# Start of a two-layer decoder step: page loads of the first half sequence wait for both weight tiles and are split over two queues

## The chip, the cores and the metric

The kernel runs on one core of one Trainium2 chip. The metric is the device time of one execution in microseconds (us). Engines go by these names: PE is TensorE, DVE is VectorE, ACT is ScalarE, POOL is GpSimd, SP is SyncE, which here only issues transfers. A transfer started by SP or ACT goes through that engine's hardware queue, one started by POOL through a software queue; all queues feed the same 16 DMA engines.

## The reference

One inference step of two layers, for a prompt of 512 tokens and 8 sample sequences of 8 new tokens that share the weights (576 tokens of width 1024).

```python
# layer 0: conv_mixer
h = x @ w_in + b_in                    # 1024 -> 3 x 2048
a, gl, z = jnp.split(h, 3, axis=-1)
u = a * jax.nn.sigmoid(gl)
up = jnp.concatenate([state, u], axis=1)          # 30 earlier rows
y = depthwise conv of up, 31 taps, + dw_b         # then layer norm
y = jax.nn.silu(y) * jax.nn.silu(z)
x = layer_norm(ALPHA * x + y @ w_out)
...
# layer 1: sparse attention; its compressed keys and values of the cached past
past = cache_kv_l[page_table]          # 8 sequences x 16 pages of 128 tokens
chunks = kseq.reshape(B, nchunk, 16, N_KV, HEAD_DIM)
parts = jnp.einsum("bcsgd,jsdh->jbcgh", chunks, w1r)
h = einsum(pe, w1) + b1 + parts[0] + parts[1] (shifted by one chunk)
kc, vc = silu(h) @ w2                  # one set for keys, one for values
```

The compression of the cached pages depends on no token of this step, so the kernel computes it inside layer 0.

## The kernel before

All data lie in one large SBUF tensor, `arena`, so most rows of the profile read `arena<-...`; the eight PSUM banks are `bank`. There is no scheduler: each engine has its program in source order, and counting semaphores join them.

**Opening.** ACT issues five loads of x (`L803`). PE transposes them (`L384`), DVE and ACT copy the result out. SP issues, in this order: the page table (`s_pg`), `load_mixer(0)` (two transfers of 512 KB, the gl and the a columns of the weights of channel tile 0, semaphore `wi_in[0]`), seven small parameter transfers (`L513` to `L518`, 37 rows of 2048 numbers and 34 short ones, all on semaphore `s_aux`), `load_state(0)`, `load_mixer(1)`, `load_compressor(0)` (1 MB of `cmp_w1`, `wc_in[0]`), `load_state(1)`, the three pieces of `cmp_w2`, and `load_compressor(1)`. POOL writes constants and then issues page loads.

**Stage A.** `UNITS_A` = 18 units u of 8 steps q. In unit u, PE computes the products of channel tile u (`mixer(u, q)`, `L1438`, one of 8 parts per step: steps 0 to 3 the gl half, steps 4 to 7 the a half). From unit 2 on PE also turns and compresses "half sequence" u - 2 (`turn_chunk`, `L1481`, and `compress`, `L1510`). Half sequence cu is sequence cu // 2 with its keys (even cu) or values (odd cu). Its 16 pages lie in buffer `xc[:, cu % 2]`, page n in partitions 8n to 8n + 7. ACT regroups them (`regroup`, `L827`) once they have landed. In unit 0, between steps 3 and 4, stands `turn_parameters()` (`L1429`, `L1431`), which waits for all seven parameter transfers. DVE gates channel tile ct (`L1086` to `L1091`, the last increments `a_free`) and then runs its 31 taps (`L1103` to `L1122`).

**Waits between the engines.** `mixer(u, 0)` waits for `wi_in[u % 2]`. `mixer(u, 4)` waits for `a_free` >= u, which DVE gives when it starts channel tile u - 1. DVE's tile ct waits for `a_ps` >= ct + 1, the end of PE's unit ct. SP's loop over u waits for `a_ps` >= u + 1, loads mixer tile u + 2 and state u + 2, stores states, and from u = 2 on loads half of the pages of half sequence u (`load_chunks`, `L501`); at u = 0 it loads those of half sequence 1. At u = 2 it also starts two copies from DRAM to DRAM, of 1.4 and 8 MB (`L551`, `L553`).

**POOL.** For each half sequence POOL issues page loads (`L726`, semaphore `xq_in`): pages 8 to 15, and for half sequence 0 all 16. After half sequences 0 and 1 it computes `bias_terms(0)` and `bias_terms(1)` (`L711` to `L716`), which wait for `wc_in` and for the turned parameters.

Of the kernel before, what the change touches and what calls it, by code (L numbers as in the profile page):

```python
# [29 lines left out]
NPG = PAST // PAGE  # L30
# [66 lines left out]
def build_program(nc, x_prompt, x_sample, state_conv, cache_kv, cache_win, page_table,  # L97
# [4 lines left out]
    with ctx:  # L102
        def sem(name):
            return ctx.enter_context(nc.semaphore(name))
# [142 lines left out]
        s_pg = sem("s_pg")  # L247
        xc_in = [sem(f"xc_in{c}") for c in range(2)]
        xq_in = [sem(f"xq_in{c}") for c in range(2)]
# [7 lines left out]
        wi_in = [sem(f"wi_in{c}") for c in range(2)]  # L257
# [219 lines left out]
        def _(sp):  # L477
# [9 lines left out]
            def load_state(ct):  # L487
                c = ct % 2
                sp.dma_start(st[0:120, c], state_conv[0].rearrange("(h b) t n -> (b t) h n", h=2)[:, :, ct * P:(ct + 1) * P]
                             ).then_inc(st_in[c], 16)  # L490
# [29 lines left out]
            def load_compressor(s):  # L520
                sp.dma_start(wc[:, s].rearrange("p j q h -> p (j q) h"),
                             cmp_w1[0, s].rearrange("(q e) d h -> (e d) q h", e=2)).then_inc(wc_in[s], 16)
# [2 lines left out]
            load_mixer(1)  # L525
            load_compressor(0)
            load_state(1)
            for g in range(2):
                sp.dma_start(w2pad[:, g, g * HD:(g + 1) * HD], cmp_w2[0, 0]).then_inc(s_w2, 16)
            sp.dma_start(w2v, cmp_w2[0, 1]).then_inc(s_w2, 16)  # L530
            load_compressor(1)
            sp.wait_ge(s_pg, 16)
            for u in range(CT):

                sp.wait_ge(a_ps, u + 1)
# [153 lines left out]
        def _(pool):  # L689
# [16 lines left out]
            def bias_terms(s):  # L706

                w = cbw[:, s]
                pool.wait_ge(wc_in[s], 16)
                pool.wait_ge(s_aev, 3)  # L710
                ch.link(pool.tensor_tensor(  # L711
                    w, wc[:, s].rearrange("p j q h -> p (j q) h"),
                    auxT[:, s * 16:(s + 1) * 16].rearrange("p (n o) -> p n o", o=1).broadcast_to([P, 16, P]), ALU.mult))
                for n in (8, 4, 2):
                    ch.link(pool.tensor_tensor(w[:, 0:n], w[:, 0:n], w[:, n:2 * n], ALU.add))
                pool.tensor_tensor(w[:, 0], w[:, 0], w[:, 1], ALU.add).then_inc(cb_sum, 1)  # L716

            pool.wait_ge(s_pg, 16)
            for cu in range(2 * NB):
                b, s = divmod(cu, 2)  # L720
                if cu >= 2:

                    pool.wait_ge(rg_ready, (cu - 1) * STEPS)
                for n in range(NPG // 2 if cu else 0, NPG):
                    pg = pool.value_load(pages[0:1, b * NPG + n:b * NPG + n + 1], min_val=0, max_val=cache_kv.shape[1] - 1)
                    pool.dma_start(xc[n * 8:n * 8 + 8, cu % 2],  # L726
                                   cache_kv[0, bass.ds(pg, 1)].rearrange("o (c s) k g d -> (o c) s (k g d)", s=STR)[:, :, s * 256:(s + 1) * 256]
                                   ).then_inc(xq_in[cu % 2], 16)
                if cu < 2:
                    bias_terms(cu)  # L730
# [70 lines left out]
        def _(act):  # L801
# [16 lines left out]
            def regroup(k):  # L818
                cu, q = divmod(k, STEPS)
                if q == 0:  # L820
                    if cu:
                        act.wait_ge(xc_in[cu % 2], (cu // 2 + cu % 2) * 128)
                    act.wait_ge(xq_in[cu % 2], (cu // 2 + 2 - cu % 2) * 128)
                if k >= 2:

                    act.wait_ge(turn_ps, TURN["chunk", (k - 2) // STEPS, (k - 2) % STEPS] + 1)
                act.copy(rg[:, k % 2].rearrange("p g (e d) -> p g e d", e=2),  # L827
                         xc[:, cu % 2, 2 * q:2 * q + 2].rearrange("p e (g d) -> p g e d", g=NKV)).then_inc(rg_ready, 1)
# [65 lines left out]
            for u in range(UNITS_A):  # L894
                for q in range(STEPS):
                    if u < CT and q == 4:
                        gate_sigmoid(u)
                    if u >= CT and q in (0, 4) and u + q > CT:
                        gate_silu((u - CT) * 2 + q // 4 - 1)
                    if u == LEAD and q == 0:  # L900
                        regroup(0)
                        regroup(1)
                    if u >= LEAD:
                        k = (u - LEAD) * STEPS + q
                        chunk_out(u - LEAD, q)
                        if k + 2 < 2 * NB * STEPS:
                            regroup(k + 2)
                    if u > LEAD and q == 0:
                        hidden(u - LEAD - 1)
                    if u > LEAD and q == 3:  # L910
                        compressed_out(u - LEAD - 1)
                    if 2 <= u < CT + 2 and q == 4:
                        squared(u - 2)
                    if 1 <= u <= CT and q == 5:
                        tail_out(u - 1)
                    if u < CT and q == 6:
                        state_out_of(u)
# [30 lines left out]
            with act.Fori(0, 2) as it:  # L948
                for t in range(TT):
                    n = ROWS[t]  # L950
# [12 lines left out]
            for t in range(TT):  # L963
                n = ROWS[t]
# [28 lines left out]
            for gp in range(2):  # L993
                with act.Fori(0, 2) as it:
                    g0 = it * 32 + gp * 64
                    for u in range(33):
                        if u < 32:
                            n = (UNITS[u][1] + 1) * P
# [5 lines left out]
                        if u >= 1:  # L1004
                            v = u - 1
                            n = (UNITS[v][1] + 1) * P
# [414 lines left out]
        def _(pe):  # L1421
# [340 lines left out]
            def step(b, c, scores=True, output=True):  # L1762
# [9 lines left out]
                def turn_weights(n):  # L1772

                    if n:
                        copied_out(n - 1)
                    pe.wait_ge(e_scl, b * 2 - (1 if n < 2 else 0))
                    for t, (col, rows, _) in enumerate(groups[n]):
                        last = pe.transpose(bank[7][0:rows, t * P:(t + 1) * P], p[:, col:col + rows], ident)
                    last.then_inc(e_pp, 1)

                def weigh(n):
                    copied_out(n)
                    if n == 0:
                        pe.wait_ge(c_stage, b)
                        pe.wait_ge(v_in[s2], (b - 1 - s2) * 24 + 48)
                        pe.wait_ge(vp_in[s2], (b - 1 - s2) * 128 + 256)

                        pe.wait_ge(e_oz, b * 4 - 3)
                    for t, (_, rows, v) in enumerate(groups[n]):
                        for g in range(2):  # L1790
                            rhs = pt[0:rows, n % 4, t * P:(t + 1) * P].rearrange("p (q g m) -> p g q m", q=TS, g=2)[:, g]
                            last = pe.matmul(bank[5 + g][:, 0:64].rearrange("p (q m) -> p q m", q=TS), v[:, g * P:(g + 1) * P], rhs,  # L1792
                                             start=n == 0 and t == 0, stop=n == 6)
                    if n == 6:
                        last.then_inc(e_pv, 1)
# [104 lines left out]
```

## Time and profile before

| | us |
|---|---|
| median of 3 runs | 1754.58 (1753.44 to 1756.29) |
| the profiled execution's own time | 1753.04 |
| its span on the core | 1751.1 |
| PE busy in the span | 1607.4 (92%) |
| DVE busy | 887.6 (51%) |
| ACT busy | 497.0 (28%) |
| POOL busy | 209.0 (12%) |

The span is from the first to the last instruction that the profiler saw; the own time of the same execution is 1.9 us longer. Times inside the trace count from the start of the span. Page rows name a place by line number, engine and operation; `SPq`, `POOLq` and `DVEq` are the sequencers of those engines, which issue transfers and handle waits.

### The profile page before, as it was taken

To read this page: it belongs to the slowest core of one execution; us is meant where nothing else is said; L and a number is where in the kernel's file an instruction comes from. 1 tells how busy PE (TensorE), PEld (TensorE's weight loads), DVE (VectorE), ACT (ScalarE), POOL (GpSimd) and SP (SyncE) were. 2 spreads that over 40 slices of the span, in tenths; PEclk is the share of its full clock that TensorE was granted. 3 is DMA by queue.
4 is the path that set the end of the run, shared out by engine and by line. 5 is a ranking of instruction groups with operands and counts; after the bars stand their busy time and mean duration, and the time that the engine had idled before them with its cause. 6 is when DMAs were issued, how large, how long until landed. Compare 5 with 4: busy or idle time off the path is not lost.

```text
span 1751.1 us, 24457 instructions
## 1 busy us (share of the span) xinstructions
PE 1607.4 (92%) x7181; PEld 1067.9 (61%) x7181; DVE 887.6 (51%) x1948; ACT 497.0 (28%) x1081; POOL 209.0 (12%) x354
## 2 busy tenths in 40 slices
PE   4889299999999998999989999997999979999897
PEld 3656166666666666753443366376787847777753
DVE  0699278878878823220440010017777754454325
ACT  0234044443434432120000000023666632333200
POOL 2511111111121200000000000002000023232100
PEclk9999699999999998999989999988999999999879
DMA  9755656676658509211002256103000045554501
GB/s 144 147 89 200 160 84 87 96 105 101 92 95 112 90 5 293 73 49 36 12 7 60 65 152 128 33 3 100 1 1 2 1 147 176 175 183 143 142 36 42
DMA packets 172647, 160.55 MB, mean 92 GB/s; under 512 B 55670, under 2 KB 150265, under 8 KB 172345
## 3 DMA queue, kind: packets, MB, share of 16 engines
q1 hardware_dynamic: 153654, 118.74, 30.2%
q0 software_dynamic: 17024, 34.69, 10.0%
q10 hardware_dynamic: 1864, 5.90, 1.0%
q8 instruction: 44, 0.72, 0.2%
q14 instruction: 61, 0.50, 0.1%
HBM read 152.41 MB, written 16.38 MB: 96 GB/s over the span
## 4 chain that ended last, share of the span: by engine, by line
PE 83%; DVE 5%; SPq 4%; DMA 4%; issue 2%; ACT 1%; POOLq 0%; POOL 0%; DVEq 0%; ACTq 0%
PE bank L1438 19%; PE bank L1510 11%; PE bank L402 9%; PE bank L1792 5%; PE bank L1727 4%; PE bank L1751 4%; PE bank L1626 4%; PE bank L1582 3%; PE bank L1870 3%; PE bank L1599 3%; PE bank L1836 3%; PE bank L1481 3%; DMA arena<-in_cmp_b_dram 2%; PE bank L1741 2%; SPq L484 2%
## 5 line engine op out<-in xcount | busy, mean ns | idle before, releaser
L1438 PE MATMUL bank<-arena 128*128 128x288 f32 x1536 | 404.5, 414 | 23.2 <-DMA arena<-in_conv_w_in_dram 16.6
L1438 PEld LDWEIGHTS bank<-arena 128*128 128x128 f32 x1536 | 287.4, 194 | 94.1 <-issue 12.4
L1108 DVE SCALAR_TENSOR_TENSOR arena<-arena 128x512 f32<-128x512 f32 x464 | 322.8, 763 | 0.0
L1510 PE MATMUL bank<-arena 128*128 128x508 f32 x512 | 238.9, 589 | 0.0
L402 PE MATMUL bank<-arena 128*128 128x512 f32 (+2 forms) x400 | 167.3, 565 | 3.3 <-DVE arena L1185 1.1
L816 ACT COPY arena<-bank 128x512 f32<-128x512 f32 x128 | 74.8, 585 | 288.5 <-PE bank L1481 288.5
L1510 PEld LDWEIGHTS bank<-arena 128*128 128x128 f32 x512 | 97.3, 190 | 74.5 <-issue 61.3
L726 POOL DMA_DIRECT2D arena<-in_cache_kv_dram x136 | 81.4, 599 | 455.8 <-issue 455.8
L402 PEld LDWEIGHTS bank<-arena 128*128 128x128 f32 (+1 forms) x400 | 73.3, 208 | 79.6 <-issue 73.7
L1481 PEld LDWEIGHTS bank<-arena 128*128 128x128 f32 x512 | 64.0, 142 | 90.6 <-issue 56.2
L1481 PE MATMUL bank<-arena 128*128 128x128 f32 x512 | 77.4, 274 | 32.4 <-ACT arena L844 32.4
L1792 PE MATMUL bank<-arena 128*128 128x64 f32 (+2 forms) x736 | 101.9, 295 | 3.9 <-DMA arena<-in_cache_kv_dram 3.9
L1792 PEld LDWEIGHTS bank<-arena 128*128 128x128 f32 (+2 forms) x736 | 98.0, 212 | 7.6 <-issue 6.0
L1727 PE MATMUL bank<-arena 128*128 128x128 f32 (+3 forms) x256 | 99.3, 476 | 1.6 <-DVE arena L1250 1.6
L827 ACT COPY arena<-arena 128x512 f32<-128x512 f32 x128 | 79.6, 623 | 42.1 <-DMA arena<-in_cache_kv_dram 42.1
L1751 PE MATMUL bank<-arena 128*128 128x64 f32 x640 | 86.6, 268 | 0.0
L794 POOL DMA_DIRECT2D arena<-in_cache_kv_dram x128 | 72.4, 566 | 98.1 <-issue 98.1
L1751 PEld LDWEIGHTS bank<-arena 128*128 128x128 f32 x640 | 82.4, 194 | 2.5 <-issue 0.4
L1002 ACT ACTIVATE arena<-bank,arena 128x128 f32<-128x128 f32 (+3 forms) x128 | 67.7, 529 | 48.3 <-DVE arena L1288 44.8
L1836 PE MATMUL bank<-arena 128*128 128x512 f32 x160 | 77.6, 609 | 0.0
L451 DVE SCALAR_TENSOR_TENSOR arena<-arena,bank 128x512 f32<-128x512 f32 x16 | 11.0, 685 | 128.5 <-PE bank L1582 57.7
L746 POOL MEMSET arena<- 128x1024 f32 x1 | 1.0, 951 | 577.4 <-ACT arena L980 577.4
(228 smaller groups left out, 1925.8 us busy)
## 6 DMA issues: line engine op xcount, KB each, us to landing
arena<-in_cache_kv_dram POOLq DMA_DIRECT2D x264, 128.0 KB, 4.5
arena<-in_cache_kv_dram SPq DMA_DIRECT2D x248, 128.0 KB, 2.6
arena<-in_conv_w_in_dram SPq DMA_DIRECT2D x48, 512.0 KB, 9.6
arena<-in_nsa_w_in_dram SPq DMA_DIRECT2D x64, 128.0 KB, 2.3
arena<-in_cache_win_dram SPq DMA_DIRECT2D x16, 512.0 KB, 4.6
out_dram<-in_cache_win_dram SPq DMA_DIRECT2D x1, 8064.0 KB
arena<-in_nsa_w_in_dram SPq DMA_DIRECT2D x24, 256.0 KB, 2.6
arena<-in_conv_w_out_dram SPq DMA_DIRECT2D x2, 2048.0 KB, 8.6
```

The lines of the kernel that those rows point to most:

```text
L402: ins = pe.matmul(bank[t][0:r, 0:width], lhs(k, t), slot, start=first, stop=last_k)
L726: pool.dma_start(xc[n * 8:n * 8 + 8, cu % 2], cache_kv[0, bass.ds(pg, 1)].rearrange("o (c s) k g d -> (o c) s (k g d)", s=STR)[:, :, s * 2 ...
L816: act.copy(xtr[:, k % 4], bank[TRB + n % 2][:, :]).then_inc(turn_ev, 1)
L827: act.copy(rg[:, k % 2].rearrange("p g (e d) -> p g e d", e=2), xc[:, cu % 2, 2 * q:2 * q + 2].rearrange("p e (g d) -> p g e d", g=NKV)).t ...
L1108: taps.append(ch.mark(dve.scalar_tensor_tensor(part, src, w, part, ALU.mult, ALU.add)))
L1438: last = pe.matmul(bank[pair + h][:, 0:HALF], weights[:, k], xT[:, k, h * HALF:(h + 1) * HALF], start=k == 0, stop=k == KT - 1)
L1481: last = pe.transpose(dst[:, g * P:(g + 1) * P], rg[:, k % 2, g], ident)
L1510: last = pe.matmul(h, wc[:, s, j, q], x4[:, :, j:j + NC], start=(q == 0 and j == 0), stop=(q == STEPS - 1 and j == 1))
L1727: pe.matmul(bank[u % 3][:, 0:n], qs[c][:, g2, i * P:(i + 1) * P], ktp[:, br, gp, 0:n], start=True, stop=True).then_inc(u_sc, 1)
L1751: last = pe.matmul(bank[5 + v % 3][:, 0:HD], probT[:, v % 2, k * P:(k + 1) * P], kvr[:, k, col:col + HD], start=k == 0, stop=k == i)
L1792: last = pe.matmul(bank[5 + g][:, 0:64].rearrange("p (q m) -> p q m", q=TS), v[:, g * P:(g + 1) * P], rhs, start=n == 0 and t == 0, stop=n ...
L1836: last = pe.matmul(s_bank[n][:, :], qb[:, c, g], ktb[n % 2][:, g], start=g == 0, stop=g == 1)
```

## The change

Three edits. First, SP waits for the page table earlier and issues pages 0 to 7 of half sequence 0 (`load_chunks(0)`) behind `load_state(1)` and ahead of `cmp_w2` and `load_compressor(1)`. Second, POOL waits, behind the page table, until both mixer tiles 0 and 1 have landed (`wi_in[0]` and `wi_in[1]` at 32), and for half sequence 0 it issues only pages 8 to 15. Third, ACT waits for half sequence 0 as it does for the others: 128 on `xc_in` and 128 on `xq_in`.

```diff
@@ sync @@
             load_mixer(1)
             load_compressor(0)
             load_state(1)
+            sp.wait_ge(s_pg, 16)
+            load_chunks(0)
             for g in range(2):
                 sp.dma_start(w2pad[:, g, g * HD:(g + 1) * HD], cmp_w2[0, 0]).then_inc(s_w2, 16)
             sp.dma_start(w2v, cmp_w2[0, 1]).then_inc(s_w2, 16)
             load_compressor(1)
-            sp.wait_ge(s_pg, 16)
             for u in range(CT):
@@ gpsimd @@
             pool.wait_ge(s_pg, 16)
+            for c in range(2):
+                pool.wait_ge(wi_in[c], 32)
             for cu in range(2 * NB):
...
-                for n in range(NPG // 2 if cu else 0, NPG):
+                for n in range(NPG // 2, NPG):
@@ scalar, regroup @@
                 if q == 0:
-                    if cu:
-                        act.wait_ge(xc_in[cu % 2], (cu // 2 + cu % 2) * 128)
-                    act.wait_ge(xq_in[cu % 2], (cu // 2 + 2 - cu % 2) * 128)
+                    act.wait_ge(xc_in[cu % 2], cu // 2 * 128 + 128)
+                    act.wait_ge(xq_in[cu % 2], cu // 2 * 128 + 128)
```

SP's program before, from the load of state 0 to the first load of the loop over u (`L484` is a mixer tile, `L489` a state, `L521` a compressor's weights, `L529` and `L530` are `cmp_w2`):

```order
L489 DMA arena<-in_state_conv_dram 120x2x128
L484 DMA arena<-in_conv_w_in_dram 128x8x128 x2
L521 DMA arena<-in_cmp_w_dram 128x16x128
L489 DMA arena<-in_state_conv_dram 120x2x128
L529 DMA arena<-in_cmp_w_dram 128x64 x2
L530 DMA arena<-in_cmp_w_dram 128x64
L521 DMA arena<-in_cmp_w_dram 128x16x128
L484 DMA arena<-in_conv_w_in_dram 128x8x128 [waits a_ps,s_pg]
```

The same stretch of SP's program now (`L500` and `L501` are one page load; seven more like it stand where rows are left out):

```order
L521 DMA arena<-in_cmp_w_dram 128x16x128
L489 DMA arena<-in_state_conv_dram 120x2x128
L500 TENSOR_LOAD pages [waits s_pg]
L500 ISA x2
L501 ISA
L501 DMA arena<-in_cache_kv_dram 8x16x256
...
L531 DMA arena<-in_cmp_w_dram 128x64 x2
L532 DMA arena<-in_cmp_w_dram 128x64
L521 DMA arena<-in_cmp_w_dram 128x16x128
L484 DMA arena<-in_conv_w_in_dram 128x8x128 [waits a_ps]
```

Eight page loads now stand ahead of `cmp_w2`, the second compressor's weights and mixer tile 2.

POOL's program before, from its last constant to the first bias terms (16 page loads, of which one is shown):

```order
L705 MEMSET arena 128x576 [waits pool_s]
L725 TENSOR_LOAD pages [waits s_pg]
L725 ISA x2
L726 ISA
L726 DMA arena<-in_cache_kv_dram 8x16x256
...
L711 TENSOR_TENSOR arena<-arena 128x2048 [waits s_aev,wc_in0]
```

The same stretch of POOL's program now (8 page loads):

```order
L706 MEMSET arena 128x576 [waits pool_s]
L728 TENSOR_LOAD pages [waits wi_in1,wi_in0,s_pg]
L728 ISA x2
L729 ISA
L729 DMA arena<-in_cache_kv_dram 8x16x256
...
L712 TENSOR_TENSOR arena<-arena 128x2048 [waits s_aev,wc_in0]
```

The first page load got two more waits, and eight page loads went from this queue. PE's and DVE's programs are the same as before.

## Rows read from the trace of the kernel before

**Rows 1.** PE's waits from 0 to 760: us in total, times, longest

```profile
PE bank L1481 <- ACT arena L844: 32.4, 1, 32.4
PE bank L1438 <- DMA arena<-in_conv_w_in_dram: 16.6, 2, 12.2
...
PE bank L1438 <- DVE arena L1091: 6.6, 1, 6.6
```

**Rows 2.** Chain that ended last, 0 to 160: start us, us, what

```profile
10.33 38.62 DMA arena<-in_cmp_b_dram
...
61.12 0.52 DVE arena L1086
...
98.47 4.04 PE bank L1438 x8
```

**Rows 3.** PE in order of time: start us, us, instructions [idle before <-releaser]

```profile
18.96 1.11 PE L384 MATMUL bank<-arena 64*128 64x64 f32 x8 [0.36 <-DMA arena<-in_x_sample_dram]
32.32 10.49 PE L1438 MATMUL bank<-arena 128*128 128x288 f32 x32 [12.25 <-DMA arena<-in_conv_w_in_dram]
...
50.95 5.85 PE L1438 MATMUL bank<-arena 128*128 128x288 f32 x16
...
76.69 0.60 PE L1481 MATMUL bank<-arena 128*128 128x128 f32 x4
```

**Rows 4.** Stretches: busy us of each engine, PEclk, DMA share, GB/s

```profile
0.00:8.00 8.00, 2.79 (x12) 2.42 (x13) 0.69 (x1) 1.87 (x2) 4.32 (x17) 1.00 0.73 258
...
24.00:32.00 8.00, 0.00 (x0) 0.00 (x0) 0.00 (x0) 0.00 (x0) 0.00 (x0) 1.00 1.09 113
```

**Rows 5.** DMA from 42 to 49, 40 slices of 0.175 us

```profile
GB/s 23 47 23 47 0 23 47 0 47 0 47 0 47 47 0 47 0 47 0 23 23 47 23 23 47 0 47 0 47 64 155 155 184 284 319 331 331 336 316 278
```

**Rows 6.** SP's queue in order of time: start us, us until issued

```profile
11.05 35.45 SPq L484 DMA_DIRECT2D arena<-in_conv_w_in_dram  x2
...
53.24 0.90 SPq L529 DMA_DIRECT2D arena<-in_cmp_w_dram  x2
...
60.97 1.01 SPq L484 DMA_DIRECT2D arena<-in_conv_w_in_dram  x2
...
63.79 15.64 SPq L501 DMA_DIRECT2D arena<-in_cache_kv_dram  x8
79.49 4.43 SPq L484 DMA_DIRECT2D arena<-in_conv_w_in_dram  x2
...
138.63 0.68 SPq L553 DMA_DIRECT2D out_dram<-in_cache_win_dram  x1
149.58 33.22 SPq L484 DMA_DIRECT2D arena<-in_conv_w_in_dram  x2
```

**Rows 7.** L484 by source line: mixer tiles 1, 2 and 3, issue to landing

```profile
DMA to landing us min/median/max: 38.2/38.9/39.7
...
DMA to landing us min/median/max: 4.0/4.8/5.6
...
DMA to landing us min/median/max: 11.2/13.7/16.3
```

**Rows 8.** POOL in order of time, the two sets of bias terms

```profile
57.03 3.61 POOL L711 TENSOR_TENSOR arena<-arena 128x2048 f32<-128x2048 f32 x1 [33.13 <-DMA arena<-in_cmp_w_dram]
...
66.65 0.64 POOL L726 DMA_DIRECT2D arena<-in_cache_kv_dram  x1 [0.44 <-issue]
...
75.81 3.62 POOL L711 TENSOR_TENSOR arena<-arena 128x2048 f32<-128x2048 f32 x1
```

**Rows 9.** DVE in order of time, three channel tiles, and taps under POOL's work

```profile
74.26 11.30 DVE L1108 SCALAR_TENSOR_TENSOR arena<-arena 128x512 f32<-128x512 f32 x6
...
97.16 0.51 DVE L1086 SCALAR_TENSOR_TENSOR arena<-bank,arena 128x288 f32<-128x288 f32 x1
...
125.01 0.51 DVE L1086 SCALAR_TENSOR_TENSOR arena<-bank,arena 128x288 f32<-128x288 f32 x1
...
136.06 4.05 DVE L1108 SCALAR_TENSOR_TENSOR arena<-arena 128x512 f32<-128x512 f32 x6
```

## The prediction

> **What bounds the kernel now.** I read the waits of PE first, since PE is busy 92% of the span. Up to 760 us it has one long wait in the middle of stage A and otherwise waits only in the opening: 16.6 us for mixer tiles, and 6.6 us for DVE [rows 1]. The chain of work that ended last says what holds the opening: from 10.33 to 48.95 it is nothing but the landing of the last small parameter transfer (`in_cmp_b`), DVE begins its first channel tile at 61.12, and at 98.47 PE goes on from DVE's second tile [rows 2]. PE in order of time agrees: the last transposition of x at 18.96, then 12.25 us of waiting for mixer tile 0, its gl half at 32.32 to 42.81, a wait for the parameters, and unit 2 begins at 76.69 [rows 3]. Behind 98.47 PE is the chain itself. So whatever brings the parameters forward brings everything forward, less what a new wait takes.
>
> I call the landing of the parameters P; it is 48.95 before. Distances from P before: DVE's first tile at P + 12.2, unit 2 at P + 27.7, PE at `mixer(2, 4)` idle until P + 49.5 with 6.6 us of slack ahead of it.
>
> **First edit of effect: the pages leave the opening.** In the first 8 us, when hardware queues carry nearly everything, the DMA engines move 258 GB/s, startup included; from 24 to 32, with POOL's pages among the rest, 113 GB/s at a busy share of 1.09 [rows 4]. Sixteen pages of 128 KB are 2.1 MB, about 19 us at 113 GB/s. Without them the x rows (2.36 MB) and mixer tile 0 (1.05 MB) are 3.4 MB, and at 258 GB/s they are there at about 13 us, not 32. What follows is the parameters. From 42 to 46.8 the record shows slices of 23 or 47 GB/s only [rows 5]: one thin stream, about 25 GB/s on average. The parameters are 37 rows of 8 KB, 303 KB: 12.1 us at 25 GB/s. The stream ends at about 47.4 and P follows 1.5 us later. So P comes at 13 + 12.1 + 1.5 = 26.6; I take 27. The upper bound is the distance that the kernel before shows: mixer tile 0 allowed PE to start at 32.32 and P is 16.6 us later, so 13 + 16.6 = 30. The lower bound is PE itself: it must finish x (at 20 before, by perhaps 16 when x is undisturbed) and 10.49 us of gl products [rows 3], which is 26.5, or 24 if these run faster. P effective is 24 to 30, I take 27, and the shift is 48.95 - 27 = 22 us.
>
> The trace shows the parameters as one thin stream while every other engine is idle. The Trainium skill, "DMA: Bandwidth & Descriptors", section "Why a DMA increments its semaphore by 16 and not by 1", says that a transfer is split over the largest number of engines up to 16 that divides its slowest dimension, so that 31 rows go to a single engine. By that rule no bandwidth freed elsewhere shortens the stream itself, only its start and the turns it shares; its figure of about 27 GiB/s per engine would make 303 KB an estimated 10.5 us and P 25.
>
> **Second edit of effect: what SP now does first.** SP is free of the blocked load of mixer tile 1 at 46.5, and reaches `cmp_w2` at 53.24, which is P + 4.3 [rows 6]. There the eight page loads go in. Eight of them take SP 15.64 us [rows 6], and the wait for the page table ahead of them is over long since. So SP reaches `cmp_w2` at P + 19.9 and, by the same steps as before (53.24 to 55.6), ends `load_compressor(1)` at P + 22.3. Queued behind is mixer tile 2: `a_ps` allows it at P + 12, as before, and it is issued at P + 22.5, 10.5 us later than before (60.97 is P + 12.0). Before, it landed 5.6 us after its issue [rows 7], at P + 18, with unit 2 not before P + 27.7, so 9.7 us of cover.
>
> How long it takes now depends on company. Mixer tile 3 is the nearest row: issued at 79.49 behind eight SP pages and beside eight POOL pages, its second transfer, 0.9 us later, landed after 16.3 us [rows 6, 7], 17.2 us in all. Tile 2 now has the same company (below) and 1 MB of compressor weights besides, about 4 us at 258 GB/s. So it lands between P + 22.5 + 6 = P + 28.5 (as if alone) and P + 22.5 + 21 = P + 43.5; by the row of tile 3 it is P + 40 to P + 43, and I take P + 41. `mixer(2, 0)` wants it at P + 28.2, behind the turning products that open unit 2 at P + 27.7 and take 0.60 us [rows 3]. PE waits 13 us there, of which the 6.6 us of slack ahead of DVE absorb a part: 6.4 us are lost.
>
> The company: POOL starts when tile 1 has landed. Before that was at 13.7 + 38.2 = 51.9, P + 3 [rows 6, 7] (the second transfer is issued 2.6 us behind the first). Its eight loads take 1.22 us each, which is 66.65 to 75.81 [rows 8], so till P + 14. The bias terms wait for `wc_in[0]`, which came at 57.03, P + 8, so they run from P + 14 to P + 23, and then POOL's pages of half sequence 1 from P + 23.5 to P + 33. That is beside mixer tile 2. Half sequence 0 itself must be regrouped at about P + 27: SP's last page is issued at P + 20, and sixteen pages at 113 GB/s [rows 4] from P + 6 end at P + 25. It has no slack, but its lateness lies inside tile 2's.
>
> **Another cost, beside it.** Bias terms on POOL slow DVE. Six taps took 11.30 us beside the second set, 4.05 us without [rows 9], 7.2 us in 10 us of POOL work. The first set ran from 57.03 to 66.2 and met DVE only from 61.12 on; now it lies wholly inside DVE's first tile. A tile takes 27.85 us undisturbed (97.16 to 125.01) and took 36.0 as the first [rows 2, 9]; it will take about 4 more, 40. So DVE lets `mixer(2, 4)` go at P + 53.5 at the earliest. That is a floor of 4 us under the loss, already covered by the 6.4. The two don't add: PE waits for the later one.
>
> **What comes later.** Mixer tile 3 and half sequence 1 are issued by about P + 57, and unit 3 begins at P + 68 plus the loss: enough, with some 5 us over. The long wait of 32.4 us [rows 1] stems from SP's load of mixer tile 5, 33.22 us to issue behind the 8 MB copy begun at 138.63 [rows 6]. The copy is itself issued after steps of unit 2, so it moves with PE and the wait keeps its length. I cost it at nothing; its cover is that no term in it is tied to the start of the program. The third edit, ACT's waits, costs nothing: one more satisfied wait in front of a copy.
>
> **Sum.** 22 gained, 6.4 lost: 15.6 us. The profiled execution took 1753.0, so 1737.4; the median of the runs is 1.5 us higher, and against it the figure is 1739. Bounds: shift 19 to 25, loss 4 to 8.7, so a gain of 10 to 21, that is 1733.5 to 1744.5.
>
> A rule that speaks against the second edit: the Trainium skill, same page, section "Issuing engines are not separate DMA queues", says that issuing from several engines only saves issuing time. By it, half of the pages on SP's queue brings the data no faster, and SP has the 15.64 us in front of tile 2. The row of tile 3 agrees in so far as two queues of pages did not hurry anything.
>
> **Rivals.**
> - *Tile 2 is hidden anyway.* If the backlog is short, PE waits under 10 us for tile 2 and DVE's floor of 4 us decides: gain 22 - 4 = 18, up to 21 with an early P: 1733.5 to 1737. For it: tile 2 alone took 5.6 us. Against: tile 3's 17.2. Chance 0.17.
> - *P moves little.* The parameters' stream is as slow as in the middle of the opening whatever runs beside it: before, P came 38.6 us after the issue, and mixer tile 1 still runs beside it on other engines. At half the speed, 24 us, P is 38.5, the shift 10.5 and the gain 4: 1750.5. Against: its speed in [rows 5] when alone. Chance 0.10.
> - *The gain is swallowed* (within 0.2%, 3.5 us): tile 2 or half sequence 0 lands at about P + 55. Chance 0.05.
> - *Slower.* One mechanism: SP's queue. Eight SP pages, 1 MB, and tile 2 crawl beside POOL's pages, and tile 3 behind them as well. It decides from a landing of tile 2 after P + 28.2 + 6.6 + 22 = P + 57, 34 us after issue. Such a time exists: tile 1 took 38.2 [rows 7], though beside a blocked queue. At 40 us the kernel takes 1760. Chance 0.06.
> - *My forecast*, gain 8 to 18: 0.62.
>
> **How the numbers follow.** 0.2%, 3.5 us, is about what a measurement here can tell from no change. The forecast's own range is 1733.5 to 1746. To leave out no more than 0.2 I take in part of the slow-parameter case and the hidden case: 1731 to 1749. Faster 0.62 + 0.17 + 0.10 minus a little for its edge, 0.88; same 0.06; slower 0.06.
>
> **What would show it.** In the trace after: the gl half of unit 0 starts at 16 to 18, not 32; `L1429` starts at about 27; DVE's first `L1088` (the shifted `L1086`) at about 39; POOL's first page at about 30; a wait of PE for `in_conv_w_in` (or for ACT's regrouping) of 9 to 15 us at the start of unit 2, about 55, and none for DVE behind it; the first tile of DVE 40 us long; the 32.4 us wait unchanged. The prediction is wrong if the parameters stay a slow stream with other traffic beside them, if pages from two queues drain faster than tile 3's row says, or if the copies' wait grows since SP is late.

## The result, and the profile after

| | median us | runs | ratio to before, 95% interval |
|---|---|---|---|
| before | 1755.26 | 8 | |
| changed | 1750.01 | 8 (1745.70 to 1752.72) | 0.997 [0.9957, 0.9983] |

The change is worth 5.2 us, 0.3%, and 15.6 were forecast; 1750.0 lies 1 us above the stated range of 1731 to 1749. Single executions spread over 7 us here, and the profiled one is the slowest of its eight (1752.72, span 1750.8); the profiled execution of before was among the faster ones of its kernel. So the two spans, 0.3 us apart, say less than the medians, and below the traces are compared by places in the opening. Line numbers behind the edit are 1 to 3 higher in the changed kernel; in the experiments they differ by a few more.

PE's waits from 0 to 760, to be read against [rows 1]:

```profile
PE bank L1483 <- ACT arena L846: 33.8, 1, 33.8
PE bank L1440 <- DMA arena<-in_conv_w_in_dram: 26.4, 2, 20.7
PE bank L384 <- DMA arena<-in_x_prompt_dram: 7.3, 4, 4.9
PE bank L1483 <- ACT arena L829: 3.0, 1, 3.0
PE bank L1431 <- DMA arena<-in_cmp_b_dram: 1.7, 1, 1.7
```

The 12.2 us for tile 0 and the 6.6 us for DVE are gone, the wait for the parameters is 1.7 instead of 6.2, and there is a new one of 20.7 us. PE in order of time (start us, us, instructions, idle before and its releaser) shows where, beside [rows 3]:

```profile
12.13 2.92 PE L384 MATMUL bank<-arena 128*128 128x128 f32 x16 [1.41 <-DMA arena<-in_x_prompt_dram]
15.57 9.76 PE L1440 MATMUL bank<-arena 128*128 128x288 f32 x32 [0.52 <-DVE arena L373]
27.01 1.19 PE L1431 MATMUL bank<-arena 37*128 37x37 f32 x16 [1.68 <-DMA arena<-in_cmp_b_dram]
...
57.07 1.09 PE L1483 MATMUL bank<-arena 128*128 128x128 f32 x4 [3.00 <-ACT arena L829]
78.84 4.21 PE L1440 MATMUL bank<-arena 128*128 128x288 f32 x8 [20.68 <-DMA arena<-in_conv_w_in_dram]
```

The gl products begin at 15.57 instead of 32.32, the parameters are there at 26.97 instead of 48.95, and PE would have begun unit 2 at 54.07 instead of 76.69. Then it waits 3.0 us for half sequence 0 and 20.68 us for mixer tile 2. SP's queue, beside [rows 6], tells when that tile was issued, and the chain of work that ended last when it landed:

```profile
9.78 13.44 SPq L484 DMA_DIRECT2D arena<-in_conv_w_in_dram  x2
...
30.97 15.87 SPq L501 DMA_DIRECT2D arena<-in_cache_kv_dram  x8
46.89 1.22 SPq L531 DMA_DIRECT2D arena<-in_cmp_w_dram  x2
...
48.79 0.82 SPq L521 DMA_DIRECT2D arena<-in_cmp_w_dram  x1
49.66 9.98 SPq L484 DMA_DIRECT2D arena<-in_conv_w_in_dram  x2
...
145.25 32.57 SPq L484 DMA_DIRECT2D arena<-in_conv_w_in_dram  x2
```

```profile
9.08 17.88 DMA arena<-in_cmp_b_dram
...
56.34 22.45 DMA arena<-in_conv_w_in_dram
78.84 4.21 PE bank L1440 x8
```

The chain shows the exchange: from 38.62 us of parameters [rows 2] to 17.88, and 22.45 us of tile 2 new. POOL's rows show the neighbours of the tile. Between its page loads from 53.62 on and its bias terms lies a wait for the second compressor's megabyte, which was issued at 48.79 and landed 16.0 us later, at 64.8:

```profile
53.62 0.64 POOL L729 DMA_DIRECT2D arena<-in_cache_kv_dram  x1 [0.45 <-issue]
...
64.86 10.50 POOL L712 TENSOR_TENSOR arena<-arena 128x2048 f32<-128x2048 f32 x1 [2.10 <-DMA arena<-in_cmp_w_dram]
```

The stretches (busy time of each engine, granted clock, DMA share, GB/s) confirm how slow this is, beside [rows 4]:

```profile
40.00:60.00 20.00, 15.16 (x65) 11.36 (x63) 20.00 (x16) 3.91 (x9) 15.18 (x12) 0.92 0.87 132
60.00:80.00 20.00, 1.16 (x3) 0.88 (x4) 19.93 (x27) 0.00 (x0) 16.41 (x7) 0.50 0.98 114
```

From 60 to 80 the DMA engines are busy at 0.98 and move 114 GB/s, the same slow rate as with pages in the opening before. PE's clock is granted at half, 1.2 GHz, while it idles (0.50 in the last row), and its first products then take 4.21 us for 8 records, against 2.11 us from 87.91 on.

The balance at unit 2: 22.6 us earlier at its start, 23.7 us of new waits, 6.6 us of the old wait for DVE gone, about 1 us for the longer time at the lower clock. The same transposition in step 5 of unit 2 stands at 104.49 before and at 100.16 after: 4.3 us earlier. No single later wait differs by more than 1.4 us, but in this execution they add up: the lead is 2.9 us behind the long wait in unit 4 (217.66 against 214.74), 1.5 us at 768 us and 0.3 us at the end.

### The profile page after: what moved, and what is told of

Same layout as the page of the kernel before. It is cut to its first block, busy times and chain, and to the rows that moved or that the text cites. A ratio compares the mean times of both kernels' runs of the same rounds, so it can differ in the third digit from the quotient of the medians.

```text
span 1750.8 us, 24458 instructions
## 1 busy us (share of the span) xinstructions
PE 1606.9 (92%) x7181; PEld 1066.6 (61%) x7181; DVE 891.4 (51%) x1948; ACT 497.0 (28%) x1081; POOL 212.3 (12%) x346
## 4 chain that ended last, share of the span: by engine, by line
PE 85%; SPq 4%; DMA 4%; DVE 3%; issue 2%; ACT 1%; POOLq 0%; POOL 0%; DVEq 0%; ACTq 0%
PE bank L1440 20%; PE bank L1512 12%; PE bank L402 9%; PE bank L1794 5%; PE bank L1729 4%; PE bank L1753 4%; PE bank L1628 4%; PE bank L1584 3%; PE bank L1872 3%; PE bank L1601 3%; PE bank L1838 3%; PE bank L1483 3%; PE bank L1743 2%; SPq L484 2%; DMA arena<-in_conv_w_in_dram 2%
## 5 line engine op out<-in xcount | busy, mean ns | idle before, releaser
L729 POOL DMA_DIRECT2D arena<-in_cache_kv_dram x128 | 76.7, 599 | 480.4 <-issue 480.4
L1483 PE MATMUL bank<-arena 128*128 128x128 f32 x512 | 78.4, 276 | 36.8 <-ACT arena L846 33.8
L797 POOL DMA_DIRECT2D arena<-in_cache_kv_dram x128 | 71.6, 560 | 98.6 <-issue 98.6
L1004 ACT ACTIVATE arena<-bank,arena 128x128 f32<-128x128 f32 (+3 forms) x128 | 67.7, 529 | 48.2 <-DVE arena L1290 45.3
```

What stands on the lines that cost most here:

```text
L729: pool.dma_start(xc[n * 8:n * 8 + 8, cu % 2], cache_kv[0, bass.ds(pg, 1)].rearrange("o (c s) k g d -> (o c) s (k g d)", s=STR)[:, :, s * 2 ...
L1483: last = pe.transpose(dst[:, g * P:(g + 1) * P], rg[:, k % 2, g], ident)
```

## The experiments

Two theories on why tile 2 was late. **Q**: the order in SP's queue, since eight page loads and the second compressor's 1 MB stand ahead of it. **C**: company, since POOL's pages of half sequence 1 move beside it. All experiments were timed beside the kernel before, whose medians were 1755.8, 1755.5 and 1755.5 in the three sessions; the changed kernel's 1750.0 was measured in another session, beside 1755.3.

**e1_hold_only.** The hold without the split: the kernel before with these two lines added, so that POOL waits for both tiles and issues all 16 pages.

```diff
             pool.wait_ge(s_pg, 16)
+            for c in range(2):
+                pool.wait_ge(wi_in[c], 32)
```

> POOL waits for both tiles but issues all 16 pages of half sequence 0 itself; SP's program and ACT's waits are those of before. Theory Q (order of SP's queue: tile 2 was late since eight pages and the 1 MB of the second compressor stood ahead of it): the parameters still land at about 27, tile 2 is issued at about 39 instead of 49.7 and lands by 55, PE's wait for in_conv_w_in at unit 2 (20.7 us after the change) falls under 3 us, DVE's second tile at about 76 decides, and the time is 13 to 19 us below the changed kernel, about 1733 to 1737. Theory C (company: any pages beside tile 2 slow it, whatever queue they stand on): POOL's 16 pages run beside it from 32 to 51, tile 2 lands at 65 or later, PE waits 8 us or more, and the time is at most 8 us below the changed kernel.

Measured: 1740.56 us, ratio 0.9922 [0.9899, 0.9945]. PE's waits:

```profile
PE bank L1483 <- ACT arena L829: 12.8, 1, 12.8
...
PE bank L1440 <- DMA arena<-in_conv_w_in_dram: 5.6, 1, 5.6
```

No wait for tile 2 shows (the 5.6 us are a later one), but that does not speak for Q: the tile was late all the same, hidden behind another wait. Its two transfers were issued at 39.9 and 40.3, and their landings were:

```profile
DMA to landing us min/median/max: 13.7/21.0/28.3
```

The second landed at 68.6, where Q said by 55 and C said 65 or later. So it was slow beside POOL's pages, with no page ahead of it in SP's queue. The wait that shows is 12.8 us for half sequence 0, whose last page POOL issued at 51.0 and which was there at 67.8; neither theory had it. Sixteen pages through one queue were late for unit 2, but without that wait PE would have stood until 68.6 for tile 2; it took that tile up at 69.4. In time neither theory is right: by the medians the hold alone is 9.4 us faster than the change as made, where Q said 13 to 19 and C at most 8. The split as made costs more than it brings.

**e2_split_only.** The changed kernel without the two added waits of POOL.

```diff
-            for c in range(2):
-                pool.wait_ge(wi_in[c], 32)
```

> The pages of half sequence 0 are split over SP and POOL, but POOL does not wait for the tiles, so eight pages (1 MB) are in the opening. Theory Q and C alike: half of the old delay of the parameters stays, they land at about 38, and tile 2 is still issued about 23 us behind them, at about 60. Q: PE waits for tile 2 as in the changed kernel, 15 us or more, since SP's order is the same, and the time is 5 to 11 us above the changed kernel, so 0 to 6 us above the kernel before. C: POOL is 10 us further with its pages, so less traffic meets tile 2, it lands within 18 us of its issue, PE waits about 10 us, and the time is about that of the changed kernel.

Measured: 1753.93 us, 0.9992 [0.9983, 1.0001]: no gain that can be told.

```profile
39.32 1.18 PE L1429 MATMUL bank<-arena 37*128 37x37 f32 x16 [1.92 <-DMA arena<-in_cmp_b_dram]
...
82.55 4.21 PE L1438 MATMUL bank<-arena 128*128 128x288 f32 x8 [15.66 <-DMA arena<-in_conv_w_in_dram]
```

With half of the pages in the opening half of the shift is left (parameters at 39.3), and the wait for tile 2 is still 15.7 us. The time is 3.9 us above the changed kernel, below the 5 to 11 of Q and above the nothing of C. The wait is the 15 us or more of Q and not the 10 of C; by the time this run does not separate them.

**e3_cmp1_late.** The changed kernel with the second compressor's megabyte behind tile 2.

```diff
-            load_compressor(1)
             for u in range(CT):
...
                 if u == 0:
+                    load_compressor(1)
                     load_chunks(1)
```

> The changed kernel with the second compressor's 1 MB loaded behind tile 2 and state 2 instead of ahead of them. Theory Q: that megabyte took from 48.8 to 64.9 to land, 16 us, and tile 2 stood behind it; without it tile 2 lands at 62 to 66 instead of 78.8, PE waits 5 to 10 us, and the time is 12 to 16 us below the changed kernel. Theory C: tile 2 meets the same POOL pages from 53.6 on and lands at 72 or later; the time is at most 7 us below. The second bias terms may come later, but unit 3 needs them only at about 130.

**e4_pages1_hold.** The changed kernel with POOL's second set of pages held.

```diff
+                if cu == 1:
+                    pool.wait_ge(wi_in[0], 64)
```

> The changed kernel, in which POOL also waits with its pages of half sequence 1 until tile 2 has landed. Theory C: without those pages the megabyte and tile 2 drain at 250 GB/s or more, tile 2 lands at about 60, PE waits under 6 us, and the time is 15 us or more below the changed kernel. Theory Q: they still stand behind SP's own pages, which end at about 56 (ACT's regrouping waited for them until 56.3), so tile 2 lands at 65 or later and the time is at most 12 us below.

**e5_both_late.** Both edits together.

> The changed kernel with both repairs: the second compressor's 1 MB behind tile 2 and state 2, and POOL's pages of half sequence 1 held until tile 2 has landed. Each alone shortened the wait for tile 2 from 20.7 us, to 10.7 (megabyte) and to 4.8 (pages). Theory D (both stood in the way, each on its own): tile 2 lands by 60, PE waits for it under 3 us, and DVE's second tile (start about 71) decides; time 1735 to 1740. Theory O (one of them hides the other, since the backlog is SP's own pages): no better than the better of the two, and the second compressor's load now moves beside both queues' pages and comes late to unit 3, so 1741 or more.

Measured: 1741.41 (0.9922 [0.9909, 0.9935]), 1743.48 (0.9936 [0.9918, 0.9954]) and 1743.25 (0.9931 [0.9919, 0.9944]). The start of tile 2's products in e3 and e4, and in e5 also tile 3's:

```profile
69.47 3.74 PE L1440 MATMUL bank<-arena 128*128 128x288 f32 x8 [10.65 <-DMA arena<-in_conv_w_in_dram]
```

```profile
63.76 4.21 PE L1442 MATMUL bank<-arena 128*128 128x288 f32 x8 [4.76 <-DMA arena<-in_conv_w_in_dram]
```

```profile
60.39 4.21 PE L1442 MATMUL bank<-arena 128*128 128x288 f32 x8 [1.39 <-DMA arena<-in_conv_w_in_dram]
102.66 3.90 PE L1442 MATMUL bank<-arena 128*128 128x288 f32 x8 [8.11 <-DMA arena<-in_conv_w_in_dram]
```

Tile 2's products start at 78.84 in the changed kernel, 69.47 without the megabyte ahead, 63.76 without POOL's pages beside, 60.39 without both. So 9.4 us were the megabyte and 15.1 us the company, and both together 18.5: neither theory alone, and both missed in numbers. For e3 Q said 62 to 66 and 12 to 16 us below the changed kernel, C 72 or later and at most 7; it was 69.5 and 8.6. For e4 C said 60 and 15 us or more, Q 65 or later and at most 12 us; it was 63.8 and, by the medians, 6.5, with 3.5 us given back in the wait of unit 4 (37.3 us in its trace). The executions of e4 lie from 1738.9 to 1750.7, and the trace is of the fastest. Yet e5 is no faster than e3 or e4. Theory D had the tile right (60.4, a wait of 1.4 us) and the time wrong. Theory O got the outcome right and its reason wrong: what PE waits for now is not the second compressor but tile 3, 8.1 us, which SP issues behind its own eight pages of half sequence 1. The place in the queue is not all of it: in e4 tile 3 was issued 2 us later and landed 6 us sooner, at 96.4 against 102.6. Why it was so slow in e5 was not tested by itself.

**e9_tile3_first.** e5, with those pages behind tile 3.

```diff
                 if u == 0:
                     load_compressor(1)
-                    load_chunks(1)
+                if u == 1:
+                    load_chunks(1)
```

> The doubly repaired kernel (second compressor behind tile 2, POOL's pages of half sequence 1 held) with SP's pages of half sequence 1 moved behind tile 3. There the wait for tile 2 was down to 1.4 us, but tile 3, issued at 75.6 behind those pages, cost 8.1 us. Theory M (the loss only moved from tile 2 to tile 3, by the same cause, pages ahead of a tile in SP's queue): PE's wait for tile 3 goes to 0 to 2 us and the time falls by 4 to 8 us below the doubly repaired kernel, 1735 to 1739. Theory N (DVE's tiles are next in line at once): PE waits for a_free instead, and the time falls by under 3 us.

Measured: 1733.49, 0.9872 [0.9857, 0.9888], 9.8 us below e5. Theory M holds, with more gained than the 4 to 8 us forecast: no wait for tile 3 is left, and all of PE's waits for tiles in the opening come to 2.9 us, 2.1 of them for tile 2.

```profile
PE bank L1444 <- DMA arena<-in_conv_w_in_dram: 2.9, 2, 2.1
```

This is the change's idea with an order that keeps it: each weight tile ahead of the pages that are needed later than it.

**e6_rows_before.** The kernel before with the 31 rows of `conv_dw_w` as two transfers.

```diff
-            sp.dma_start(aux[0:TAPS, :], conv_dw_w[0]).then_inc(s_aux, 16)
+            for r0, r1 in ((0, 16), (16, TAPS)):
+                sp.dma_start(aux[r0:r1, :], conv_dw_w[0, r0:r1]).then_inc(s_aux, 16)
...
-                pe.wait_ge(s_aux, 112)
+                pe.wait_ge(s_aux, 128)
```

> The kernel before with one edit: the 31 rows of conv_dw_w are loaded as 16 rows and 15 rows, two transfers, with one more count on s_aux. Theory E (31 rows go to one DMA engine, and that thin stream is what held the parameters and SP's queue): the slices of 23 and 47 GB/s vanish, the parameters land before PE has finished its gl half at 42.8, SP's load of tile 1 is issued within a few us instead of 35, PE's wait of 6.2 us is gone, and the time falls by 6 to 9 us to about 1748. Theory F (the stream is slow by the pages beside it, whatever engine it is on): the parameters land after 44 and the time falls by at most 4 us.

**e7_rows_after.** The same edit in the changed kernel.

> The changed kernel with the same edit. Theory E: the parameters land before 20, SP is free of tile 1 before 20 and issues its pages from about 20 instead of 31, POOL starts about 10 us earlier too, and PE is through unit 0 at about 36. SP then reaches the second compressor's load at about 38 and tile 2 right behind, 10 us earlier than in the changed kernel while PE is only 2 us earlier, so PE's wait for tile 2 falls from 20.7 us to 8 to 14: time 8 to 14 us below the changed kernel, 1736 to 1742. Theory F: nothing in the opening is faster, the time is within 3 us of the changed kernel.

**e8_rows_both.** The same edit in e5.

> The changed kernel with the three edits together: rows in 16 and 15, the second compressor behind tile 2, POOL's pages of half sequence 1 held until tile 2 has landed. Theory E and D: SP's pages end at about 36, tile 2 is issued as soon as PE frees its buffer (about 36) and lands by 45, ahead of unit 2 at 52; half sequence 0 is there too. No wait of PE between 27 and unit 2, step 4, where DVE's second tile (start about 71) decides; 1732 to 1737, the fastest so far. If DVE's tile is longer than 36 us beside POOL's bias terms, the gain over the double repair is lost there: 1737 to 1740.

Measured: e6 1743.85 (0.9945 [0.9927, 0.9963]), e7 1742.25 (0.9919 [0.9906, 0.9932]), e8 1732.60 (0.9858 [0.9841, 0.9875]). In e6 the parameters are turned at 40.01 with no wait, right behind the gl products:

```profile
40.01 1.18 PE L1430 MATMUL bank<-arena 37*128 37x37 f32 x16
```

In the changed kernel the stream still shows from 16 to 24, in 40 slices of 0.2 us:

```profile
GB/s 118 41 8 41 0 0 41 41 0 41 41 0 41 41 0 41 41 0 41 41 0 41 41 0 41 0 41 41 0 41 41 0 41 41 0 41 41 0 41 100
```

In e7 it is gone, and with it the long issue of SP's load of tile 1, 3.04 us against 13.44:

```profile
10.15 3.04 SPq L484 DMA_DIRECT2D arena<-in_conv_w_in_dram  x2
```

The rows of 8 KB themselves show it: in the changed kernel the 37 of them move almost all one after another, from 13.1 to 25.9, 0.31 us each where nothing else moves; in e7 they move side by side, from 12.3 to 16.7. So theory E holds: the transfer of 31 rows was one thin stream because of its shape, and it also blocked SP. The Trainium skill's rule on the number of engines ("DMA: Bandwidth & Descriptors", "Why a DMA increments its semaphore by 16 and not by 1") gives 16 and 15 engines for the two halves, against one for 31 rows; the trace agrees in so far as one row at a time moves before and many at once behind. One point of E missed: in e6, where POOL's pages are in the opening, tile 1's load still took 17.83 us to issue, and not a few. In time e6 gained 11.6 us by the medians where 6 to 9 were expected, with executions from 1738.0 to 1753.5. e7 gained 7.8 us on the changed kernel where 8 to 14 were expected, and PE's wait fell to 17.7 us and not to 8 to 14: tile 2, issued from 40.4 on, still meets pages and is there only at 67.7. e8 is inside its range of 1732 to 1737, but not as expected: 14.0 us of waiting for tile 3 appeared that I had not seen.

```profile
PE bank L1443 <- DMA arena<-in_conv_w_in_dram: 16.7, 3, 14.0
```

**e10_rows_tile3.** e9 with the rows in 16 and 15.

> The same with the rows of conv_dw_w in 16 and 15. Before this edit the combination waited 14.0 us for tile 3. Theory M: that wait goes to 0 to 3 us, DVE's tiles then hold PE for part of what is freed, and the time is 8 to 13 us below 1732.6: 1720 to 1725. Theory N: DVE takes all but 5 us of it: 1727 to 1730.

Measured: 1727.36, 0.9844 [0.9829, 0.9859]: 5.2 us below e8. The median lies in N's range (1727 to 1730) and not in M's (1720 to 1725), but the trace has M's mechanism. The wait for tile 3 is gone, as M says, and no wait for DVE's gate appears, against N:

```profile
PE bank L1488 <- ACT arena L851: 37.6, 2, 35.5
PE bank L1445 <- DMA arena<-in_conv_w_in_dram: 6.4, 2, 4.4
```

But the wait in unit 4 is 35.5 us here and was 30.7 in e8: part of the gain is given back behind the large copy. The two profiled executions are 9.4 us apart, and e8's four executions spread from 1727.1 to 1737.8, so how much this edit is worth stays uncertain between 5 and 9 us.

**e11_rows_spread and e12_spread_before.** The 8 MB copy in 8 pieces, one in each of SP's units 3 to 10, in e10 and in the kernel before.

```diff
-                    sp.dma_start(win_s[0, :, 0:WIN - TS].rearrange("b t k g d -> b (t k g d)"),
-                                 cache_win[0, :, TS:WIN].rearrange("b t k g d -> b (t k g d)")).then_inc(s_cpy, 16)
+                if 3 <= u < 3 + NB:
+                    sp.dma_start(win_s[0, u - 3, 0:WIN - TS].rearrange("t k g d -> t (k g d)"),
+                                 cache_win[0, u - 3, TS:WIN].rearrange("t k g d -> t (k g d)")).then_inc(s_cpy, 16)
...
-            sp.wait_ge(s_cpy, 112)
+            sp.wait_ge(s_cpy, 224)
```

> The same, and the 8 MB copy of the window cache is issued as 8 copies of 1 MB, one in each of SP's units 3 to 10, instead of one at unit 2. Theory B (the wait of about 33 us in unit 4 is SP blocked behind the one large copy): SP's load of tile 5 is issued within 10 us instead of 33, PE's wait of about 33 us falls under 5 us, and each unit of 34 us has room for its 5 us of copy: 25 to 33 us below the kernel without this edit. Rival R (the same bytes are in the way wherever they stand, the wait only spreads over units 5 to 12): under 12 us.

> The kernel before with the spread copies alone. Theory B: the wait of 32.4 us is the copy's own and independent of the opening, so it goes here as well, and the time falls by 25 to 33 us to 1723 to 1730, with the opening as it was (parameters at 49, DVE's second tile at 97). If the opening's lateness and the copy's wait overlap in some way, the two gains do not add: this falls by clearly more or less than the same edit does behind the opening's repairs.

Measured: e11 1694.47, 0.9649 [0.9634, 0.9663], 32.9 us below e10; e12 1722.18, 0.9801 [0.9787, 0.9814], 33.3 us below before, 0.3 us more than B's range. Theory B holds in both, and the two gains add. PE's waits in e11:

```profile
PE bank L1446 <- DMA arena<-in_conv_w_in_dram: 7.4, 2, 5.5
PE bank L384 <- DMA arena<-in_x_prompt_dram: 6.4, 4, 4.8
PE bank L1489 <- ACT arena L852: 4.5, 1, 4.5
```

A piece of 1 MB does not hold SP's next tile load, which took 1.07 us to issue where it took 33.22 behind the whole copy [rows 6]:

```profile
149.67 0.63 SPq L558 DMA_DIRECT2D out_dram<-in_cache_win_dram  x1
153.37 1.07 SPq L484 DMA_DIRECT2D arena<-in_conv_w_in_dram  x2
```

In e12 the opening is as slow as it was and the long wait is 2.7 us:

```profile
PE bank L1430 <- DMA arena<-in_cmp_b_dram: 6.6, 1, 6.6
PE bank L1439 <- DVE arena L1092: 6.2, 1, 6.2
PE bank L1482 <- ACT arena L845: 3.0, 2, 2.7
```

e11 is the fastest kernel here, 3.5% below before. The edit both cuts the copy and moves it later; the two were not tried apart.

## Why the prediction was wrong

**The shift, 22 us: right.** P was predicted at 27 and came at 26.96, 22.0 us earlier. Pages out of the opening let x and tile 0 in by 15.6, and the thin stream then set P: its rows moved from 13.1 to 25.9, forecast from 13 on for 12.1 us. The lower bound from PE was near: it waited 1.7 us.

**SP's order: right in its places.** The pages were forecast to be issued from P + 4.3 to P + 19.9 and ran from P + 4.0 to P + 19.9. Tile 2's load was forecast at P + 22.5 and began at P + 22.7. POOL's first page was forecast at about 30 and came at 31.9, its second set at P + 23.5 and came at P + 26.7.

**How long tile 2 takes: wrong, and this is the step that failed.** I said P + 41, at most P + 43.5; it landed at 78.8, P + 51.8. The sum was 17.2 us from tile 3's row plus "about 4 us at 258 GB/s" for the compressor's megabyte; from P + 22.5 that makes P + 43.7, and I took less than my own sum. That megabyte took 16.0 us to land, and tile 2 followed 14.0 us behind it. I took the rate of a stretch without pages for a transfer that had pages on both sides, though the row of 113 GB/s in the same group [rows 4] was the nearer one: 1 MB at 113 is 9 us, which is what e3 finds (9.4). The row of tile 3 was itself too short a price: in e3, where no megabyte stands ahead, tile 2 still took 20.9 us from its issue at 48.5. Against P + 41 that is 5.4 us more for the megabyte, 3.7 more for the tile and 2.7 left out of my own sum; less the 1 us by which e3 issued the tile sooner than forecast, these make up the 10.8 us by which it was late.

**The loss, 6.4 us: wrong by the same amount.** PE waited 3.0 + 20.7 instead of 13 us. Less the slack of 6.6, and with about 1 us of lower clock, that is 18 us lost of 22.6, and 4.3 us are left at unit 2. The range's loss ended at 8.7. The nearest rival was the swallowed gain, whose condition, tile 2 at about P + 55, was nearly met; it had 0.05.

**Half sequence 0 without slack: nearly right.** It came 3.0 us late; I had it inside tile 2's lateness, and it is ahead of it in PE's program, so it is, in time.

**DVE's first tile: right in kind.** Forecast 40 us, measured 37.5, against 36.0 before. DVE's floor did not decide, as forecast.

```profile
38.34 0.52 DVE L1088 SCALAR_TENSOR_TENSOR arena<-bank,arena 128x288 f32<-128x288 f32 x1 [9.48 <-PE bank L1440]
...
75.84 0.51 DVE L1088 SCALAR_TENSOR_TENSOR arena<-bank,arena 128x288 f32<-128x288 f32 x1
```

**What comes later at nothing: right in the main.** The long wait was 33.8 us against 32.4, and e12 shows that it has its own cause and adds to the opening. Tile 3 had its time in the changed kernel only because tile 2 was so late: with tile 2 repaired PE waited 8.1 us for it (e5) and 14.0 (e8), which my "some 5 us over" hid.

The split without the hold gave nothing that can be told (e2). With one queue the last page of half sequence 0 was issued at 51.0 and there at 67.8, and PE waited 12.8 us for it (e1); with two it was issued at 46.1 and there at 56.3, and PE waited 3.0 us. The 4.9 us of issuing are only a part of the difference; the rest is traffic, and it was not priced by itself. The Trainium skill ("DMA: Bandwidth & Descriptors", section "Issuing engines are not separate DMA queues") says that issuing from several engines only saves issuing time; the runs agree in part, as that saving was not small here.

## What to carry to other kernels

When a load is moved forward in a queue, price everything behind it at the rate of the traffic that it will then meet, not at the rate of the quiet stretch it leaves. A wait that has gone does not show that its transfer came in time: look at the landing, as another wait can hide it (e1). Put transfers in one in-order queue by the time at which they are needed, and look one deadline further than the one repaired: tile 2, then tile 3, then the copy were late in turn. The stall behind one large transfer was met here by cutting that transfer and spreading the pieces; that was worth six times the whole change.

## What the runs showed of the hardware

Cutting one load of 31 rows in 16 and 15 was worth 11.6 us by the medians in the kernel before (by the interval 6.5 to 12.8), where 6 to 9 were expected; SP's next load was no longer held for 35.45 us [rows 6] but for 17.83. With page loads into 8 partitions in the traffic, the DMA engines are busy at 0.98 and move 114 GB/s (60 to 80 in the changed kernel), against 250 GB/s at 0.72 in its first 8 us, without them. A transfer of 512 KB that landed within 5.6 us with little beside it [rows 7] took 28.3 us beside POOL's pages (e1). What limits this traffic was not measured by itself and stays open. The wait of about 33 us stood behind a single copy of 8 MB issued 11 us ahead of the load that it blocked.
